# Reordering score products and evictions in the attention stage of a three-layer network

## The edit

In TensorE's program `scores(4)` moves from behind `turned(3)` to directly behind `turned(2)`, `scores(5)` moves ahead of `part(3, 1, 1)`, and `last_values()` moves behind `turned(4)` and `scores(6)`. In ScalarE's program the eviction `turned(3)` moves behind `weights(4)` and the rounding of a weight tile (`ahead`), and `weights(5)` moves ahead of the two evictions `project(3, ...)`. VectorE's and GpSimd's programs are as they were. It acts in both of the first two layers.

```diff
@@ -930,17 +930,17 @@  (TensorE)
                 q.wait_ge(*ce_turned[l])
                 values(0, 4, 5)
                 turned(2)
+                scores(4)
                 part(3, 1, 0)
                 values(1)
                 values(2)
                 turned(3)
-                scores(4)
+                scores(5)
                 part(3, 1, 1)
                 values(3)
-                scores(5)
-                last_values()
                 turned(4)
                 scores(6)
+                last_values()
                 evicted(3)
                 q.wait_ge(*roped_g[l, "qc"])
                 transposed(11, 12)
@@ -1337,12 +1337,12 @@  (ScalarE)
                 weights(3)
                 transposed(9)
                 turned(2)
-                turned(3)
                 weights(4)
                 ahead(l, "in", 3, 1)
+                turned(3)
+                weights(5)
                 project(3, 0, 6)
                 project(3, 1, 7)
-                weights(5)
                 turned(4)
                 weights(6)
                 ahead(l, "in", 5, 0)
```

## The computation

```python
top = min(DSA_TOPK_MAX, L // 4)              # 64 of 256 keys
def chunk(args):
    qc, qic, wc, tc = args
    dots = jnp.einsum('bqhi,bsi->bqhs', qic, ki).astype(jnp.float32) * IDX_DIM ** -0.5
    score = jnp.einsum('bqh,bqhs->bqs', wc.astype(jnp.float32) * IDX_HEADS ** -0.5, jax.nn.relu(dots))
    score = jnp.where(keys[None, None, :] <= tc[None, :, None], score, NEG)
    top_s, sel = lax.top_k(score, top)
    ...
    s = jnp.einsum('bqhd,bqkd->bqhk', qc, kg).astype(jnp.float32) * SCALE
    p, _ = masked_softmax(s, ok[:, :, None, :])
    return jnp.einsum('bqhk,bqkd->bqhd', p.astype(vg.dtype), vg)
```

## Where the time went without the edit

| | |
|---|---|
| device time, median of 3 runs | 1108.01 us (1107.72 to 1108.8) |
| profiled execution | 1107.72 us, span 1106.4 us |
| mean granted TensorE clock of it | 0.982 |
| TensorE busy | 1058.3 us, 96% of the span |
| VectorE busy | 770.1 us, 70% |
| ScalarE busy | 540.3 us, 49% |
| GpSimd busy | 273.1 us, 25% |
| TensorE on the chain that ended last | 85% |

### Profiler output for the unedited kernel

How to read it: one execution, slowest core, us unless ns; L and a number is a source line. 1 busy time by engine, 2 the same in 40 slices (tenths; PEclk the granted TensorE clock), 3 DMA queues, 4 the chain that set the end, 5 groups by cost and what they waited for, 6 DMA issues and landing times.

```text
span 1106.4 us, 15784 instructions
## 1 busy us (share of the span) xinstructions
PE 1058.3 (96%) x6186; PEld 895.5 (81%) x6186; DVE 770.1 (70%) x1251; ACT 540.3 (49%) x797; POOL 273.1 (25%) x382
## 2 busy tenths in 40 slices
PE   9998999999999988999999999789999999999997
PEld 6767788888877757688888878789999977888886
DVE  6986568787777886468777777866562347766665
ACT  5455466546445545456545446534333445343432
POOL 1363500000000453500000002155878980000000
PEclk9989999999999999999999999899999999999999
DMA  9442255555553431265555552523444464645441
GB/s 360 143 148 93 78 169 193 192 179 205 170 197 144 152 134 65 77 216 194 192 199 184 167 198 105 188 96 102 147 134 146 161 221 177 220 164 202 175 152 39
DMA packets 26713, 179.22 MB, mean 162 GB/s; under 512 B 2960, under 2 KB 2960, under 8 KB 6160
## 3 DMA queue, kind: packets, MB, share of 16 engines
q1 hardware_dynamic: 26640, 178.22, 46.2%
HBM read 177.16 MB, written 1.05 MB: 161 GB/s over the span
## 4 chain that ended last, share of the span: by engine, by line
PE 85%; DVE 8%; ACT 4%; POOL 2%; issue 1%; DVEq 0%; ACTq 0%; POOLq 0%
PE pb L596 18%; PE pb L597 9%; PE pb L622 6%; PE pb L624 6%; PE pb L623 6%; PE pb L534 5%; PE pb L535 5%; PE pb L537 5%; PE pb L559 3%; PE pb L560 3%; PE pb L561 3%; PE pb L601 3%; POOL wlo L2377 2%; PE pb L848 2%; PE pb L600 1%
## 5 line engine op out<-in xcount | busy, mean ns | idle before, releaser
L1562 DVE TENSOR_TENSOR wlo<-raw,whi 128x2048 fp32r<-128x2048 f32 x118 | 272.9, 2315 | 108.8 <-ACT whi L1147 108.8
L2377 POOL TENSOR_TENSOR wlo<-raw,whi 128x256 fp32r<-128x256 f32 x332 | 246.8, 783 | 374.0 <-ACT whi L1147 374.0
L1147 ACT ACTIVATE whi<-raw 128x2048 fp32r<-128x2048 f32 (+1 forms) x165 | 305.0, 1852 | 54.0 <-PE pb L624 22.0
L596 PE MATMUL pb<-hb,whi 128*128 128x512 f32 x840 | 301.9, 398 | 0.9 <-DVE hb L1584 0.9
L597 PE MATMUL pb<-hb,wlo 128*128 128x256 f32 x840 | 235.8, 281 | 0.0
L596 PEld LDWEIGHTS pb<-hb,whi 128*128 128x128 f32 x840 | 158.0, 188 | 35.3 <-issue 1.1
L597 PEld LDWEIGHTS pb<-hb,wlo 128*128 128x128 f32 x840 | 158.8, 189 | 5.1
L559 PE MATMUL pb<-hb,whi 128*128 128x256 f32 x376 | 110.6, 294 | 11.6 <-DVE XN L2212 5.6
L622 PE MATMUL pb<-whi,gh 128*128 128x512 f32 x288 | 114.0, 396 | 0.0
L624 PE MATMUL pb<-whi,gl 128*128 128x512 f32 x288 | 113.9, 396 | 0.0
L623 PE MATMUL pb<-wlo,gh 128*128 128x512 f32 x288 | 113.9, 396 | 0.0
(11 more groups left out here) (365 smaller groups left out, 1604.3 us busy)
## 6 DMA issues: line engine op xcount, KB each, us to landing
raw<-wst SPq DMA_DIRECT2D x160, 1024.0 KB, 4.9
raw<-wst SPq DMA_DIRECT2D x8, 512.0 KB, 3.7
gb<-gains SPq DMA_DIRECT2D x3, 512.0 KB, 5.9
X<-x SPq DMA_DIRECT2D x4, 256.0 KB, 6.6
out<-X SPq DMA_DIRECT2D x4, 256.0 KB, 2.0
PQ<-prm SPq DMA_DIRECT2D x1, 909.0 KB, 4.6
prmt<-prm SPq DMA_DIRECT2D x1, 547.0 KB, 5.8
raw<-wst SPq DMA_DIRECT2D x2, 256.0 KB, 7.1
```

What stands on the lines that cost most here:

```text
L596: e.matmul(both, wh[:, k, s], hb2[:, k, :, :].rearrange("p i q -> p (i q)"), start=k == 0, stop=False)
L1147: e.activation(whi[:, split_slot(m), 0:w], raw[:, m % RAW, 0:w], ACT.Copy).then_inc(*hi(m))
L1562: e.tensor_tensor(wlo[:, split_slot(m), 0:w], raw[:, m % RAW, 0:w], whi[:, split_slot(m), 0:w].bitcast(F32), ALU.subtract).then_inc(*lo_v(m))
L2377: g = e.tensor_tensor(wlo[:, split_slot(m), s], raw[:, m % RAW, s], whi[:, split_slot(m), s].bitcast(F32), ALU.subtract)
```

## Forecast, written ahead of the run

TensorE, busy for 96% of the span and in order, was taken to set the end. Net waits of (5.6 - 2.5) + (5.9 - 2.5) = 6.5 us, with the clock even, gave 1114.5 us, range 1110.8 to 1119.0.

## On the chip

Run time went up by 0.65%.

The changed kernel takes 1116.41 us (median of four runs, 1115.03 to 1117.42) against 1108.40 us for the kernel before (also four runs, the three above and one more): a ratio of 1.0065, with a 95% interval of 1.0041 to 1.0090. Timed again beside other runs of the kernel before it took 1115.39 us against 1107.35 us, a ratio of 1.0075 (1.0055 to 1.0096). Three more executions of the changed kernel took 1111.82, 1117.49 and 1119.47 us. The change costs about 8 us.

What follows compares the result with a forecast made beforehand.

Steps and rivals of the forecast that it cites:

- The new wait: TensorE, behind the transposes of pair 2, stands still until VectorE's selection mask is written: 5.6 us in layer 0, 5.9 in layer 1.
- The wait for the rope: TensorE's 2.50 us wait per layer for GpSimd's rope, at transposes 11 and 12, should vanish, with 2.8 us of `last_values` between.
- The sum of waits: TensorE's new mask waits less the removed rope waits over both layers: (5.6 - 2.5) + (5.9 - 2.5) = 6.5 us more.
- The clock: TensorE's half-clock stretches in attention: new ones behind the new waits taken as equal to old ones lost, 3 us either way.
- The strongest counter-case: Removed waits take half-clock stretches along (about 2 and 3 us), new ones cost no clock: about 1109.5 us; same-time chance 0.07.

## Afterwards

### Why the prediction was nearly right, and where it was off

The cause of the 8 us is that TensorE, which takes its matmuls in order, now meets the selection mask 5 to 6 us before VectorE has written it, in each of the two layers, and after standing still works at half clock. With the mask made ready early, by leaving out part of VectorE's top-k rounds, the same order of work took 1098.28 us, 0.9917 of the kernel before (0.9889 to 0.9945); with the mask at its usual time it took 1116.41 us. The same rounds left out of the old order changed nothing (1108.07 us, a ratio of 1.0003). With the scores of pair 4 moved alone, and the rest of the order as before, the kernel took about 1122 us.

Point by point:

- **The new wait was forecast as 5.6 and 5.9 us.** Right: one trace shows 5.04 and 5.96 us, another 5.97 us twice. The Trainium skill, in "TensorE: Matmul & The Clock Gate" (Step-by-step: what each phase is for), says that only weight loads are pulled ahead and matmuls keep the program's order. The traces agree: between the transposes of pair 2 and the first matmul on the mask TensorE was idle in both layers, while the projection matmuls that the kernel before ran in that time stood behind it in the program.
- **The wait for the rope, 2.5 us a layer, was forecast to vanish.** It did, but for another reason than the one given, which is luck. The prediction held that the rope waits for the eviction of block 3, and that the moved `last_values` fills the time. Before, the eviction was over at 102.1 us and the rope started at 106.6 us, when GpSimd had finished splitting a weight tile. `last_values` stood ahead of the same transposes before, too, so its move adds no work ahead of them. What frees the rope, as the traces show it, is that ScalarE rounds that tile ahead of the eviction `turned(3)`; no run moved the rounding alone. With ScalarE's old order and the scores of pair 4 moved alone, the rope's wait stayed at 2.5 us in both layers. In the changed kernel the split ends at 109.8 us, the rope starts at 112.0 us behind the eviction, and TensorE comes at 116.9 us, when the rope is done.
- **The sum of waits, 6.5 us.** A little high. The prediction said that nothing else is removed, but TensorE's wait of 0.34 us a layer for an eviction also went, so 11.0 to 11.9 us came and 5.7 us went, a net 5.3 to 6.2 us. With the long waits of either kernel filled by matmuls, so that the clock stays up behind them, the changed order took 1.0010 and the old one 0.9968 of the time before: a difference of 0.42%, or 4.7 us, with intervals of about 2 us on either.
- **The clock was taken as even**, the half-clock stretches that come with the new waits against those that go with the old ones. This is the term that was mis-sized. Filling the new wait gave the changed kernel about 7 us back (1115.39 and 1116.41 against 1108.76 us), filling the old one gave the kernel before 3.5 us (0.9968). So by these runs the clock costs the change some 3.5 us net; by the intervals of their ratios that is uncertain by about 3 us. The traces leave 2 to 3 us for it, 8 us less the net waits of 5.3 to 6.2 us. (That 3.5 us and the 4.7 us above add up to the measured 8 us follows from how they are formed, as the same runs stand in both.) The prediction had the waits up to about 1 us too high and the clock 2 to 3.5 us too low, so its time of 1114.5 us owes something to luck. The Trainium skill, in "TensorE: Matmul & The Clock Gate" (HAM oscillation — how this bites in real kernels), describes TensorE falling back to half clock in waits for data between bursts of matmuls. The traces agree: granted clock 0.50 behind the 5 to 6 us of idling, and 1.00 in the same stretch once the idling was filled.
- **The strongest counter-case**, in which the new waits cost no clock, did not come about: both traces of the changed kernel show 0.50 behind both waits.

What stays open is why the clock falls where it does. Between one execution of the changed kernel and one with its wait filled, which ended 6.9 us earlier, 4.8 us lie directly behind the two waits, 1.6 us late in layer 1 behind shorter waits, and 0.8 us net between the two attention stages, where the granted clock was 0.50 from 338 to 341 us in the one and 1.00 in the other; the first of the two was also 0.3 us ahead before any of this. No edit touches that last place, and no run shows how the filled wait acts on it.

### What to carry to other kernels

Before moving an instruction up an in-order queue, look up when its latest operand is written, and compare that with when the queue would now reach it. Here it was the last step of a serial top-k on another engine, and 5 to 6 us were lost each time, plus a stretch at half clock behind it that cost 2.0 to 2.6 us. The order itself was good: it pays about 9 us as soon as the mask is early, so the move to make is to speed up the writer first, and then pull up the reader.

### What the runs showed of the hardware

Idle matmul time can be made cheap: 20 useless matmuls in a wait of 5 to 6 us took 7 us off the time, and 9 of them in a wait of 2.5 us took 3.5 us off (ratio 0.9968, 0.9951 to 0.9985). So a wait of 2.5 us can already be followed by half clock: in the kernel before, the clock fell during that wait in layer 1 (0.50 from 439.0 us).

It need not take a long wait. In layer 0 of the same execution the clock was still 1.00 at 113 us, behind the wait of 2.5 us, and fell at about 118 us, after waits of 0.56, 0.63 and 0.39 us. In the changed order with the mask early, where neither long wait is left, it fell behind the same three short waits in both layers (0.50 at 118 to 120 us and at 446 to 448 us).

Nor does the effect of a filled wait end behind it. In both executions with a filled wait the clock was 1.00 from 75 to 659 us, through the same short waits. In five of the six executions profiled without filling it also fell somewhere from 333 to 343 us, between the two attention stages.
